# Experts ordered by load, with 64-token items of two products for the least loaded

### What is the reference?

```python
def _moe(h, router, w1, w3, w2):                       # h: 256 tokens x 1024
    logits = (hf @ router).astype(jnp.float32)
    top_v, top_i = lax.top_k(logits, TOP_K)            # 2 of 8
    top_w = jax.nn.softmax(top_v, axis=-1)
    ...
    for e in range(N_EXPERTS):                         # w1, w3: 1024 x 3584, w2: 3584 x 1024, f32
        y = y + gates[:, e:e + 1] * _swiglu(hf, w1[e], w3[e], w2[e])
```

### What was edited?

Experts are ranked by load (expert 0 is put first). The five first places are heavy items of up to 128 tokens with three products; the three last are light items of up to 64 tokens, in which the hi and the lo part of the tokens stand side by side in the 128 columns, so that two products (tokens with the hi and with the lo part of the weights) take the place of three. Spare items are light as well, for the tokens from 128 on of a heavy expert and from 64 on of a light one, up to four of them. A light item's two halves are added by products with a folded identity, on their way to the transposed layout. The order is heavy, light, heavy, light, heavy, heavy, heavy, light, and then the spares. A chunk of w1 or w3 holds 512 rows of one matrix with 1024 columns (rows of 4 KB), or, for the last 512 columns, 1024 rows of 2 KB; SiLU, product and transposes work on 512 columns at a time. The core of the diff:

```diff
-SPARE = 2 * T // (P + 1)
+LIGHT_CAP = 64
+N_HEAVY, N_LIGHT = 5, 3
+SPARE = 4
 N_ITEMS = N_EXPERTS + SPARE
+PAIRS = 2
+SLOT_PLACE = (0, 5, 1, 6, 2, 3, 4, 7)
...
+UP_WIDE = 1024
+UP_BLOCKS = -(-D_EXPERT // UP_WIDE)
 UPS, DOWNS = D_EXPERT // 256, ET // 4
 PER_EXPERT = UPS + DOWNS
+WIDE_UPS = 4 * (UP_BLOCKS - 1)
+TURNS = D_EXPERT // 512
+
+
+def up_chunk(j):
+
+    if j < WIDE_UPS:
+        return j // 4, (j % 4) // 2, j % 2
+    return UP_BLOCKS - 1, j - WIDE_UPS, 0
+
+
+def up_end(block, mat):
+
+    return 4 * (4 * block + 2 * mat + 2 if block < UP_BLOCKS - 1 else WIDE_UPS + mat + 1)
+
+
+SILU_AT = {up_end(h // 2, 0) + 3 + h % 2: h for h in range(TURNS)}
+EH_AT = {up_end(h // 2, 1) + 3 + h % 2: h for h in range(TURNS)}
+TURN_AT = {up_end(h // 2, 1) + 2 + 2 * (h % 2): h for h in range(TURNS)}
+HE_AT = {up_end(h // 2, 1) + 7 + 2 * (h % 2): h for h in range(TURNS)}
...
 def expert_landed(j):
 
-    return 16 * sum(2 if m < UPS else 1 for m in range(j % RING, j + 1, RING))
+    return 16 * len(range(j % RING, j + 1, RING))
...
-                        up(n, 256 * j, A["o_exp_w1"][0, e], A["o_exp_w3"][0, e])
+                        block, mat, part = up_chunk(j)
+                        w = A["o_exp_w3" if mat else "o_exp_w1"][0, e]
+                        if j < WIDE_UPS:
+                            put_in(n, slot(n, 4, UP_WIDE), cols(w, UP_WIDE * block, UP_WIDE, (512 * part, 512 * part + 512)))
+                        else:
+                            put_in(n, slot(n), cols(w, UP_WIDE * block, 512))
...
-            with sp.Fori(1, N_EXPERTS) as e:
-                expert(e, e)
-
             sp.wait_ge(s_items_ready, 2)
-            n_items = sp.value_load(item_list[0:1, 3:4], min_val=N_EXPERTS, max_val=N_ITEMS)
-            for s in range(SPARE):
-                with sp.If(n_items > N_EXPERTS + s):
-                    e = sp.value_load(item_list[0:1, s:s + 1], min_val=0, max_val=N_EXPERTS - 1)
-                    expert(e, N_EXPERTS + s)
+            for t in range(1, N_EXPERTS):
+                expert(sp.value_load(item_list[0:1, t:t + 1], min_val=0, max_val=N_EXPERTS - 1), t)
+            n_light = sp.value_load(item_list[0:1, N_ITEMS:N_ITEMS + 1], min_val=1, max_val=1 + SPARE)
+            for t in range(N_EXPERTS, N_ITEMS):
+                with sp.If(n_light > t - N_EXPERTS + 1):
+                    expert(sp.value_load(item_list[0:1, t:t + 1], min_val=0, max_val=N_EXPERTS - 1), t)
...
-            def expert(it):
-
-                def turn(j):
-
-                    pe.wait_ge(s_eh_ready, UPS * it + j + 3)
-                    pe.wait_ge(s_he_ready, UPS * it + j + 1)
-                    if j < 2:
-                        pe.wait_ge(s_y_added, 4 * it + 3 + j)
-                    for i in range(2):
-                        mm = pe.transpose(psum[:, 4 + j % 2, i * P:(i + 1) * P], e_h[:, j % 2, i * P:(i + 1) * P], ident)
+            def expert(it, light=None):
+
+                def turn(h):
+
+                    pe.wait_ge(s_eh_ready, TURNS * it + h + 3)
+                    pe.wait_ge(s_he_ready, TURNS * it + h + 1)
+                    if h < 2:
+                        pe.wait_ge(s_y_added, 4 * it + 3 + h)
+                    for i in range(4):
+                        c = slice(i * P, (i + 1) * P)
+                        if light is None:
+                            mm = pe.transpose(psum[:, 4 + h % 2, c], e_h[:, h % 2, c], ident)
+                        else:
+                            for m, src in enumerate((e_h, e_b)):
+                                at = T * m + LIGHT_CAP * i
+                                mm = pe.matmul(psum[:, 4 + h % 2, at:at + LIGHT_CAP], src[:, h % 2, c], fold, start=True, stop=True)
                     mm.then_inc(s_ht_ready, 1)
 
+                def weights(out, a_hi, a_lo, b_hi, b_lo, start, stop):
+
+                    if light is None:
+                        return product(out, [(a_hi, a_lo, b_hi, b_lo)], start, stop)
+                    pe.matmul(out, a_hi, b_hi, start=start, stop=False)
+                    return pe.matmul(out, a_hi, b_lo, start=False, stop=stop)
+
                 pe.wait_ge(s_xg_ready, 2 * it + 2)
+                if light is not None:
+                    pe.wait_ge(s_light_x, light + 1)
                 for q in range(QUARTERS):
                     b = q % SPLIT
                     pe.wait_ge(s_split_lo, QUARTERS * it + q + 1)
                     if q < UP_QUARTERS:
                         j = q // 4
-                        if q % 4 == 0:
-                            pe.wait_ge(s_eh_ready, UPS * it + j + 1)
+                        block, mat, part = up_chunk(j)
+                        if q % 4 == 0 and part == 0:
+                            if mat == 0 and block:
+                                pe.wait_ge(s_up_silu, TURNS * it + 2 * block)
+                            elif mat:
+                                pe.wait_ge(s_eh_ready, TURNS * it + 2 * block + 2)
+                                pe.wait_ge(s_y_added, 4 * it + 2)
                         w = [v[:, b, :].rearrange("p (k n) -> p k n", k=2) for v in (w_hi, w_lo)]
-                        k0 = 2 * (q % 4)
-                        mm = product(bank(j % 2), [(x_hi[:, k0 + k, :], x_lo[:, k0 + k, :], w[0][:, k, :], w[1][:, k, :])
-                                                   for k in range(2)], q % 4 == 0, q % 4 == 3)
+                        for i in range(2):
+                            if j < WIDE_UPS:
+                                k, to, first, last = 4 * part + q % 4, 2 * mat + i, True, True
+                            else:
+                                k, to, first, last = 2 * (q % 4) + i, 2 * mat, i == 0, i == 1
+                            mm = weights(bank(to), x_hi[:, k, :], x_lo[:, k, :], w[0][:, i, :], w[1][:, i, :],
+                                         first and part == 0 and q % 4 == 0,
+                                         last and q % 4 == 3 and (part == 1 or j >= WIDE_UPS))
                     else:
                         i = q - UP_QUARTERS
                         if i == 0:
                             pe.wait_ge(s_put_sb, it + 1)
-                        if i % 2 == 0:
-                            pe.wait_ge(s_he_ready, UPS * it + i // 2 + 3)
+                        if i % 4 == 0:
+                            pe.wait_ge(s_he_ready, TURNS * it + i // 4 + 3)
                         for half in range(2):
                             c = slice(512 * half, 512 * half + 512)
-                            mm = product(bank(6 + half), [(he_hi[:, i, :], he_lo[:, i, :], w_hi[:, b, c], w_lo[:, b, c])],
+                            mm = weights(bank(6 + half), he_hi[:, i, :], he_lo[:, i, :], w_hi[:, b, c], w_lo[:, b, c],
                                          i == 0, i == ET - 1)
                     mm.then_inc(s_quarter_used, 1)
-                    if q % 4 == 3 and 7 <= q < UP_QUARTERS + 4:
-                        turn(q // 4 - 1)
+                    if q in TURN_AT:
+                        turn(TURN_AT[q])
...
-            n_items = pe.value_load(item_list[0:1, 3:4], min_val=N_EXPERTS, max_val=N_ITEMS)
-            with pe.Fori(0, n_items) as it:
+            with pe.Fori(0, PAIRS) as i:
+                expert(2 * i)
+                expert(2 * i + 1, i)
+            with pe.Fori(2 * PAIRS, PAIRS + N_HEAVY) as it:
                 expert(it)
+            pe.wait_ge(s_items_ready, 2)
+            n_light = pe.value_load(item_list[0:1, N_ITEMS:N_ITEMS + 1], min_val=1, max_val=1 + SPARE)
+            with pe.Fori(0, n_light) as i:
+                expert(i + PAIRS + N_HEAVY, i + PAIRS)
...
-                    if r == 3 and 1 <= j <= UPS:
-
-                        act.activation(e_silu[:, (j - 1) % 2, :], bank((j - 1) % 2)[:, 0:256], ACT.Silu).then_inc(s_up_silu, 1)
-                    if r == 3 and 2 <= j <= UPS + 1:
-                        act.wait_ge(s_ht_ready, UPS * it + j - 1)
-                        act.activation(he_hi[:, 2 * j - 4:2 * j - 2, :].rearrange("p k s -> p (k s)"),
-                                       bank(4 + j % 2)[:, 0:256], ACT.Copy).then_inc(s_he_hi, 1)
+                    if q in SILU_AT:
+                        h = SILU_AT[q]
+                        act.wait_ge(s_quarter_used, QUARTERS * it + SPLIT + up_end(h // 2, 0))
+                        if h >= 2:
+                            act.wait_ge(s_ht_ready, TURNS * it + h - 1)
+                        act.activation(e_h[:, h % 2, :], bank(h % 2), ACT.Silu if light is None else ACT.Copy).then_inc(s_up_silu, 1)
+                    if light is not None and q in EH_AT:
+                        h = EH_AT[q]
+                        act.wait_ge(s_quarter_used, QUARTERS * it + SPLIT + up_end(h // 2, 1))
+                        act.activation(e_b[:, h % 2, :], bank(2 + h % 2 if h < TURNS - 1 else 2), ACT.Copy).then_inc(s_eh_ready, 1)
+                    if q in HE_AT:
+                        h = HE_AT[q]
```

(171 more changed lines are left out.)

7 lines of the change are left out of this document (5 added, 2 removed).

### What does the profiler show before the change?

One profiled execution on the slowest core, in us unless ns is written; L12 is line 12 of the kernel. 1 busy time (PEld: TensorE's weight loads), 2 busy tenths in 40 slices (PEclk: granted clock), 3 DMA queues, 4 the chain that ended last, 5 costly groups with the idle time before them and its releaser, 6 DMA issues.

```text
span 2653.8 us, 34068 instructions
## 1 busy us (share of the span) xinstructions
PE 2513.9 (95%) x11814; PEld 1944.5 (73%) x11814; DVE 1665.4 (63%) x2361; ACT 1322.8 (50%) x1871; POOL 56.5 (2%) x93
## 2 busy tenths in 40 slices
PE   6899799999889899999999999999999899998998
PEld 3334488888544778887888888888888687777997
DVE  2573423344323388889898989898989636733554
ACT  3112222234212277878787877787777423321443
POOL 0000000000040000000000000000000300000000
PEclk8999899999998899999999999999999899999999
DMA  9855233222120289999999999999999522223551
GB/s 378 285 209 178 64 95 95 95 88 99 50 82 32 64 257 367 316 374 314 366 324 343 348 343 351 334 357 331 362 327 366 204 96 96 96 95 127 190 185 53
DMA packets 388458, 579.64 MB, mean 218 GB/s; under 512 B 6688, under 2 KB 289440, under 8 KB 387744
## 3 DMA queue, kind: packets, MB, share of 16 engines
q1 hardware_dynamic: 388240, 578.12, 63.6%
q0 software_dynamic: 144, 0.52, 0.1%
HBM read 577.57 MB, written 1.05 MB: 218 GB/s over the span
## 4 chain that ended last, share of the span: by engine, by line
PE 76%; DVE 8%; DMA 7%; issue 4%; DVEq 2%; ACT 2%; SPq 0%; ACTq 0%
PE psum L663 19%; PE psum L670 16%; PE psum L672 16%; PE psum L671 16%; DMA ring<-in_o_exp_w 6%; DVE region_r L1945 3%; PE psum L790 2%; PE psum L683 2%; DVEq L1702 1%; ACT region_r L1442 1%; PE psum L704 1%; DVE rstd L1591 1%; PE psum L908 1%; PE psum L907 1%; DVE region L1938 1%
## 5 line engine op out<-in xcount | busy, mean ns | idle before, releaser
L670 PE MATMUL psum<-region_r 128*128 128x512 f32 (+1 forms) x2552 | 958.0, 375 | 27.1 <-DVE region_r L1760 12.2
L1945 DVE TENSOR_TENSOR region_r<-ring,region_r 128x1024 fp32r<-128x1024 f32 x756 | 895.2, 1222 | 81.4 <-ACT region_r L1442 54.0
L672 PE MATMUL psum<-region_r 128*128 128x512 f32 (+1 forms) x2552 | 942.5, 369 | 0.0
L671 PE MATMUL psum<-region_r 128*128 128x512 f32 (+1 forms) x2552 | 941.2, 369 | 0.0
L1442 ACT ACTIVATE region_r<-ring 128x1024 fp32r<-128x1024 f32 x756 | 780.9, 1058 | 200.7 <-PE psum L672 116.8
L670 PEld LDWEIGHTS psum<-region_r 128*128 128x128 f32 x2552 | 482.6, 189 | 124.8 <-issue 30.8
L672 PEld LDWEIGHTS psum<-region_r 128*128 128x128 f32 x2552 | 482.4, 189 | 81.8
L671 PEld LDWEIGHTS psum<-region_r 128*128 128x128 f32 x2552 | 483.0, 189 | 74.5
L663 PE MATMUL psum<-H,ring 128*128 128x256 f32 (+3 forms) x800 | 188.7, 400 | 9.0 <-ACT H L1269 6.1
L663 PEld LDWEIGHTS psum<-H,ring 128*128 128x128 f32 (+1 forms) x800 | 142.6, 183 | 51.2 <-issue 25.7
L663 PE MATMUL psum<-region,ring 128*128 128x256 f32 (+2 forms) x640 | 153.8, 401 | 11.4 <-DVE region L1801 8.7
(11 more groups left out here) (288 smaller groups left out, 2001.6 us busy)
## 6 DMA issues: line engine op xcount, KB each, us to landing
ring<-in_o_exp_w SPq DMA_DIRECT2D x252, 1024.0 KB, 8.8
ring<-in_o_exp_w SPq DMA_DIRECT2D x63, 2048.0 KB, 9.4
ring<-in_w_ada SPq DMA_DIRECT2D x24, 2048.0 KB, 10.2
ring<-in_w_ff SPq DMA_DIRECT2D x16, 2048.0 KB, 8.5
ring<-in_e_ffn_w SPq DMA_DIRECT2D x22, 1024.0 KB, 7.7
ring<-in_w_in SPq DMA_DIRECT2D x10, 2048.0 KB, 8.4
region<-in_e_w_in SPq DMA_DIRECT2D x4, 2048.0 KB, 17.9
ring<-in_e_ffn_w SPq DMA_DIRECT2D x4, 2048.0 KB, 7.9
```

The lines of the kernel that those rows point to most:

```text
L670: pe.matmul(out, a_hi, b_hi, start=first, stop=False)
L671: pe.matmul(out, a_hi, b_lo, start=False, stop=False)
L672: mm = pe.matmul(out, a_lo, b_hi, start=False, stop=last)
L1945: dve.tensor_tensor(w_lo[:, q % SPLIT, :], ring[:, expert_slot(j), r * QUARTER:(r + 1) * QUARTER], w_hi[:, q % SPLIT, :].bitcast(F32), ALU ...
```

### How long did it take before?

| what | value |
|---|---|
| median of 3 runs | 2654.16 us (2653.69 to 2656.83) |
| time of the profiled execution | 2655.57 us |
| span of its trace | 2653.8 us |
| granted TensorE clock, mean | 0.971 |
| TensorE matmuls busy | 2513.9 us, 95% of the span |
| VectorE busy | 1665.4 us, 63% |
| ScalarE busy | 1322.8 us, 50% |
| read from HBM | 577.57 MB, 218 GB/s over the span |
| VectorE splits of expert weights | x756, 1222 ns each |
| chain that ended last | PE 76%, DVE 8%, DMA 7%, issue 4% |

### What was predicted before the run?

TensorE bounds the expert stage at 127.5 us an item, with VectorE and transfers close behind; 28 to 36 us from light items and 5 to 10 from heavy ones, less 2 for routing, gave 38 us less: 2616 us, range 2588 to 2646.

### Faster or slower?

New time over old: 0.9898, so faster.

| what | before | after |
|---|---|---|
| median, 4 runs each | 2654.14 us (2653.69 to 2656.83) | 2628.26 us (2623.70 to 2630.67) |
| profiled execution: time / span | 2655.57 / 2653.8 us | 2626.65 / 2624.9 us |
| granted TensorE clock, mean | 0.971 | 0.969 |

The changed kernel is faster by 25.9 us: ratio 0.9898, 95% interval 0.9884 to 0.9912. The two profiled executions lie 28.9 us apart.

The account below looks back on a forecast made before the run.

Parts of the forecast that it names:

- the forecast reason: Expert stage: light items fall from six to four products a quarter, so TensorE no longer sets their time; 38 us less.
- 28 to 36 were forecast: Expert stage: total saving from three light experts and one spare, at 7 to 9 us a light item.
- What holds a light item: Light items: VectorE, 103 us plus an estimated 16 us, holds an item at about 118 to 121 us; transfers 107 us.
- Heavy items gain 1 to 2 us by fewer waits for data: Heavy items keep six products a quarter; wider rows take away the last waits for data, 5 to 10 us for five.
- A sum without the loop's cost: Whole kernel: light items, heavy items and about 2 us of routing arithmetic sum to 38 us less; no loop term.
- The small risk: Light quarters: TensorE, idle a third, gets a lower clock; at half clock four products take 1.8 us, eating the gain.
- The strongest way to the other side: Expert stage: loads force a tenth item, about 119 us, giving 2735 us; chance one in eight.
- The 2 us for longer routing arithmetic: Routing arithmetic: it becomes longer and costs perhaps 2 us.

### Why was the prediction right in its direction and range, and where its steps missed?

The measured time, 2628.3 us, lies in the forecast range of 2588 to 2646 us. The gain was 25.9 us where 38 were forecast. The direction was right for the forecast reason; that the time lies well inside the range owes something to misses of both signs. By the profiled executions the expert stage gave 24 us instead of 38: the light items gave 21.7 where 28 to 36 were forecast, the jump back of a loop took 6.0 where nothing was, and the start of the stage came 2.1 us earlier where 2 us more were allowed for.

**Main cause.** The least loaded experts, run with two products, are no longer held by TensorE: an item falls from 127.9 to 121.4 us, three of them together by 19 us and the fourth by 2.4 us. With a third product put back alone, a light item took 135.0 us and the kernel 2679.2 us, so the two products are what makes the light items gain. They gain only with the wider rows, though: with the rows of 1 KB put back alone, light items took 126.6 to 130.0 us, heavy ones 129.0 to 129.8 us and the kernel 2668.4 us, beside 2656.3 us for the kernel before on that chip. With either part taken out the change is a loss.

**What holds a light item: right, a little low.** The forecast put it at 118 to 121 us by VectorE, 84 splits of 1.22 us and some 16 us of other work, and not at the 76 us of TensorE's products. Measured: 121.4 us, with VectorE busy 107.5 of 118 us. With VectorE's split halved in light items they took 111.6 to 114.7 us. The step added VectorE's work and left the transfers out as merely second. With half the bytes transferred light items took 116.1 us, so transfers add 5.3 us though their sum, 107 us, is below VectorE's. ScalarE waited 9.8 us for data in one light item; that the two limits take turns through the three chunks of the ring is inferred. The gain was 6.5 us an item where 7 to 9 was forecast.

**Heavy items gain 1 to 2 us by fewer waits for data: right size, wrong mechanism.** They fell from 127.9 to 126.4 us. With one item in each loop body, but the wide rows kept, they took 127.9 us, so the new rows and the new steps of 512 columns together gave them nothing over the old ones; with the rows of 1 KB put back alone, heavy items without a table load took 129.0 to 129.8 us, so the wide rows win back what they lose otherwise. What went was a table load of ScalarE (1283 ns), the exchange of its function tables, between the last work of one item and the first split of the next. The old loop body began with one in every item, and had a second further on; the changed kernel's loop of three heavy items had neither. With one heavy item moved ahead of the loop so that the loads left it, the heavy items took 126.3 us and the kernel 2614.2 us. The Trainium skill ("ScalarE: Activation LUTs", "What ACT_TABLE_LOAD costs") gives about 1283 ns for the load, as measured here, and about 1380 ns of drain in addition. The trace shows no such gap: in the run with one item in each body a load starts at 1191.09 us, as the instruction before it ends, and the next instruction starts at 1192.39 us, 0.02 us after the load's end.

**A sum without the loop's cost: the step that failed.** The forecast took the new loops as free. The jump back of the loop over pairs of a heavy and a light item cost about 6 us over the kernel before and 7.3 us over the other heavy items; the rest of the difference is about the table loads, which that item has and the others have not. ScalarE stood 5.1 us before its first instruction, the granted clock was 0.50 from 1190 to about 1196.5 us, and TensorE worked the last 4 us of that at half clock. With bodies of one item no wait of 5 us was left and items 1 to 8 took 997.2 instead of 1002.7 us, although four heavy items had table loads in them. Nothing in the profile holds ScalarE there, but the instruction queues moved six packets in those 5 us, and none for hundreds of us of the loops with one item in a body: none from 1195 to 2060 us in the kernel before, none from 1063 to 1278 us in the run with bodies of one item. That ScalarE waited for these packets is inferred, as the trace does not say whose they were. The Trainium skill ("Runtime: NRT & Kernel Launch", "Instruction fetch mechanics") says that a taken branch whose target is outside the small window already fetched has to fetch it first. The trace agrees in the place of the stall, behind a jump back, and in the packets there; at which length of body the fetching begins was not tested.

**The small risk came true in part.** The forecast named a lower clock in light items as a way to lose. In the third light item the granted clock was 0.50 from about 1903.5 to 1913.5 us, after TensorE had been busy 2.4 of 4 us. ScalarE waited 3.7 us for TensorE there, and the item took 125.6 us, 4.2 more than its like. In the second light item the clock fell for about 3.5 us and the item took 121.4 us, no longer than the other two, which kept full clock. It is no accident of one run: with the heavy items first and one of them ahead of the loop, the first light item had two such falls of 7 us and took 125.7 us beside 119.3 to 121.0 us, and in items 1 to 8 of the kernel before there was none.

**The strongest way to the other side did not come.** The forecast gave one chance in eight that the loads of the experts make a tenth item. None ran, as there were 756 splits again. The rows of the kernel before did not tell the loads, so this was luck. The 2 us for longer routing arithmetic did not show either: the first gather of the stage starts at 926.79 us, 2.1 us earlier than before.

The account of the two profiled runs: start of the stage 2.1 us earlier, first item 1.6 us shorter, light items 19.3 + 2.4 us, three heavy items 4.6 us, the item behind the jump back 6.0 us longer (24 us by the stage's end, 2085.1 to 2061.1 us), and 4.8 us in the rest of the kernel. That rest is not changed in its work, and its granted clock differed in stretches (0.79 against 0.83 in the first 40 us); its cause stays open.

### What carries over to other kernels?

Where the busiest engine has others close behind it, taking a third off its work buys only the distance to the next. In the kernel before TensorE was busy 127 of the 128 us of an item, the DMA engines all of it and VectorE 113 us. So add up every engine's and the transfers' time for one item first, and leave room above the largest for the waits of one for another: a light item took 121.4 us, 12% more than the 108.8 us for which VectorE was busy in it. Count what a new loop structure costs apart from its arithmetic: table loads at the head of the body, and the jump back of a longer one. Here moving one item ahead of the loop and keeping one item in each body brought the ratio to the kernel before from 0.9898 to 0.9833 (2614.2 us).

### What did the runs show of the hardware that was not expected?

- A stall of 5.1 us of ScalarE at the jump back of a body of two items (6.2 us with the rows of 1 KB, 2.1 us with the third product), none with bodies of one item. With bodies of one item the loop also ran for hundreds of us without a packet on the instruction queues.
- Rows of 1 KB cost more in the changed kernel than their rate says. In the same stretch of a heavy item both kernels moved about as much (323 against 325 GB/s over 57 us), but heavy items took 129.0 to 129.8 us with them, although these items had no table load, and 127.9 us in the kernel before. Whether the longer steps of 512 columns make the difference was not tried.
- A table load of 1283 ns had no gap behind it (next instruction after 0.02 us).
- The granted clock fell to 0.50 in light items after TensorE had stood still for only 1.6 us in one piece (1900.3 to 1901.9 us).
